# Two places each for normalised and swapped rotary tiles, with the cosine product beside the swap

### What does this kernel compute?

```python
def rms_norm(x, g):
    y = x32 * lax.rsqrt(jnp.mean(x32 * x32, axis=-1, keepdims=True) + EPS)
    return (y * g.astype(F32)).astype(x.dtype)

def rope(x):
    ...
    x1, x2 = x32[..., :half], x32[..., half:]
    return jnp.concatenate([x1 * cos - x2 * sin, x2 * cos + x1 * sin], axis=-1).astype(x.dtype)

def hybrid_layer(x, mem, ...):
    h = rms_norm(x, ln_g)
    u = jnp.einsum('bsd,de->bse', h, w_in)
    ...
    o_dl = dilated_mixture(rope(rms_norm(heads(q_dl, N_HEADS_DIL), qk_g[2])),
                           rope(rms_norm(heads(k_dl, N_HEADS_DIL), qk_g[3])),
                           heads(v_dl, N_HEADS_DIL)).reshape(B, S, W_DIL)
    ...
    merged = g[:, :, 0] * y_sb + g[:, :, 1] * y_fx + g[:, :, 2] * y_dl + g[:, :, 3] * y_mm
    return x + jnp.einsum('bsd,de->bse', merged, w_out)
```

### What does the change do?

`normed` gets a second place (in `o_norm`), the second place of `turned` moves to `inv_den`, and the cosine product is written to the last two slots of `probs` instead of over `normed`. The product stands in post3, beside the swap's transfers, where it waits only for `normed`; the sine product and the sum (post4) come at the end of the next tile, and the split (post5) in the middle of the tile behind that one. Half of the head sums and value transposes of the dilated branch and the memory go to the bank `acc1`. The value and memory tiles run post2 two tiles late instead of one, the memory's stages come later among the value tiles, and at the program's start the low halves of the first tokens are computed after, not before, the last tokens are copied.

```diff
             if h == 0:
-                for r in waiting[4]:
-                    add("post4", r)
-                waiting[5] += waiting[4]
-                waiting[4] = []
+                for r in waiting[5]:
+                    add("post5", r)
+                waiting[5] = []
...
                 for r in waiting[3]:
                     add("post3", r)
-                for r in waiting[5]:
-                    add("post5", r)
-                waiting[5] = []
-                waiting[4] += [r for r in waiting[3] if r.rope]
+                for r in waiting[4]:
+                    add("post4", r)
+                waiting[5] = waiting[4]
+                waiting[4] = [r for r in waiting[3] if r.rope]
                 waiting[3] = []
                 waiting[2].append(t)
...
-          [("mem_square",), ("mem_scale",)] + [("mem_t", c) for c in range(4)])
-    dense(pair_of("mk", MM) + pair_of("mv", MM))
+          [("room",)] * 5 + [("mem_square",), ("mem_scale",)] + [("mem_t", c) for c in range(4)], lag=2)
+    dense(pair_of("mk", MM) + pair_of("mv", MM), lag=2)
...
-        turned_of = [turned[:, :], probs[:, P_SLOTS - 1, :]]
+        normed_of = [normed[:, :], o_norm[:, :]]
+        turned_of = [turned[:, :], inv_den[:, :]]
...
+        in_other_bank = set([t.n for t in tiles if t.n in head_summed.n or t.n in v_turned.n
+                             if t.branch == DIL or t.kind in ("mk", "mv")][1::2])
...
+        def turn_place(t):
+
+            return A1 if t.n in in_other_bank else T
...
+        def rope_place(t):
+            return rope_tiles.index(t.n) % 2 if t.rope else 0
+
+        def normed_place(t):
+            return normed_of[rope_place(t)]
+
+        def cosine_place(t):
+            return probs[:, 1 + rope_place(t), :]
...
-                dve.wait_ge(x_placed, 4 * u + 4)
-                dve.wait_ge(params_in, 16 * DEPTH)
...
+            x_place(0)
+            x_place(1)
+            dve.wait_ge(x_placed, 4)
+            dve.wait_ge(params_in, 16 * DEPTH)
+            first_low(0, 0)
+            first_low(0, 1)
+            x_place(2)
+            x_place(3)
+            dve.wait_ge(x_placed, 8)
+            for kt in range(KT):
+                if kt >= 2:
+                    first_low(0, kt)
+                first_low(1, kt)
...
-                        dve.tensor_tensor(swapped, normed[:, :], swapped, ALU.add).then_inc(rope_done.sem, 1)
+                        dve.tensor_tensor(swapped, cosine_place(t), swapped, ALU.add).then_inc(rope_done.sem, 1)
...
-                    elif kind == "post4":
-                        t = s[1]
-                        pool.wait_ge(*halves_there(t))
-                        pool.tensor_tensor(normed[:, :], normed[:, :], rope[:, 0, :], ALU.mult).then_inc(cos_done.sem, 1)
+                    elif kind == "post3" and s[1].rope:
+                        t = s[1]
+                        pool.wait_ge(*normed_ready.of(t.n))
+                        pool.tensor_tensor(cosine_place(t), normed_place(t), rope[:, 0, :], ALU.mult).then_inc(cos_done.sem, 1)
```

### What does the profiler show before the change?

How to read it: one execution, slowest core, us unless ns; L and a number is a source line. 1 busy time by engine, 2 the same in 40 slices (tenths; PEclk the granted TensorE clock), 3 DMA queues, 4 the chain that set the end, 5 groups by cost and what they waited for, 6 DMA issues and landing times.

```text
span 1451.1 us, 17623 instructions
## 1 busy us (share of the span) xinstructions
PE 1352.4 (93%) x6234; PEld 1048.6 (72%) x6234; DVE 485.3 (33%) x765; ACT 664.3 (46%) x1233; POOL 687.0 (47%) x571
## 2 busy tenths in 40 slices
PE   7987999998899999999998789999889999999998
PEld 5655878765667688888876578778656677888876
DVE  3456240234422122223335553213433312222231
ACT  5334422367444454544444434225664445454441
POOL 3445631244323267767545566213432423776762
PEclk9998999999999999999999999999999999999999
DMA  7443331121222134434354334112122221444442
GB/s 214 122 102 94 88 73 37 37 51 44 52 50 59 44 96 109 115 100 117 98 156 120 95 88 109 30 31 51 44 51 52 52 64 50 108 113 105 106 116 87
DMA packets 210031, 120.78 MB, mean 83 GB/s; under 512 B 9752, under 2 KB 200472, under 8 KB 209944
## 3 DMA queue, kind: packets, MB, share of 16 engines
q1 hardware_dynamic: 209944, 119.66, 31.7%
HBM read 107.04 MB, written 6.29 MB: 78 GB/s over the span
## 4 chain that ended last, share of the span: by engine, by line
PE 74%; DVE 9%; ACT 7%; POOL 5%; issue 4%; DMA 1%; SPq 0%; DVEq 0%; ACTq 0%; POOLq 0%
PE dense L728 56%; PE score L728 9%; PE acc L728 3%; PE out L728 3%; POOL normed L1646 2%; POOL w_lo L1601 2%; ACT w_hi L1145 1%; DVE turned L1467 1%; DVE normed L1456 1%; PE turn L728 1%; DVE negmax L1509 1%; DVE raw L1409 1%; DVE probs L1467 1%; PE turn L863 1%; ACT dq_hi L1221 1%
## 5 line engine op out<-in xcount | busy, mean ns | idle before, releaser
L1601 POOL TENSOR_TENSOR w_lo<-w_raw,w_hi 128x512 fp32r<-128x512 f32 (+1 forms) x404 | 489.0, 1216 | 671.9 <-ACT w_hi L1145 627.1
L728 PE MATMUL dense<-h_hi,w_hi 128*128 128x512 f32 x1168 | 511.2, 438 | 25.5 <-DVE raw L1409 20.7
L728 PE MATMUL dense<-h_lo,w_hi 128*128 128x512 f32 x1168 | 467.2, 400 | 0.0
L728 PE MATMUL dense<-h_hi,w_lo 128*128 128x512 f32 x1168 | 466.7, 400 | 0.0
L728 PEld LDWEIGHTS dense<-h_hi,w_hi 128*128 128x128 f32 x1168 | 226.3, 194 | 98.8 <-DVE raw L1409 26.8
L728 PEld LDWEIGHTS dense<-h_lo,w_hi 128*128 128x128 f32 x1168 | 226.6, 194 | 54.3 <-issue 14.2
L1145 ACT ACTIVATE w_hi<-w_raw 128x512 fp32r<-128x512 f32 (+1 forms) x401 | 232.7, 584 | 66.4 <-PE dense L728 64.1
L728 PEld LDWEIGHTS dense<-h_hi,w_lo 128*128 128x128 f32 x1168 | 225.6, 193 | 50.6
L1407 DVE TENSOR_TENSOR sig<-dense,x_rstd_row 128x512 f32<-128x512 f32 x48 | 33.2, 692 | 212.0 <-issue 122.7
L1409 DVE TENSOR_TENSOR raw<-dense,x_rstd_row 128x512 f32<-128x512 f32 x80 | 55.1, 688 | 136.4 <-PE dense L728 107.9
L1198 ACT ACTIVATE sig<-sig 128x512 f32<-128x512 f32 x48 | 30.3, 632 | 125.9 <-DVE sig L1407 125.9
(11 more groups left out here) (252 smaller groups left out, 1901.4 us busy)
## 6 DMA issues: line engine op xcount, KB each, us to landing
w_raw<-in_w_in SPq DMA_DIRECT2D x292, 256.0 KB, 2.9
w_raw<-in_w_out SPq DMA_DIRECT2D x32, 256.0 KB, 2.8
x_scratch<-v_dil SPq DMA_DIRECT2D x16, 256.0 KB, 3.5
w_raw<-in_w_mem_kv SPq DMA_DIRECT2D x16, 256.0 KB, 2.8
v_dil<-x_scratch SPq DMA_DIRECT2D x16, 256.0 KB, 2.8
turned<-normed SPq DMA_DIRECT2D x48, 64.0 KB, 2.0
probs<-normed SPq DMA_DIRECT2D x48, 64.0 KB, 2.0
silu_z<-in_mem SPq DMA_DIRECT2D x4, 512.0 KB
```

What stands on the lines that cost most here:

```text
L728: return nc.tensor.matmul(o, lhsT, rhs, start=start, stop=stop, skip_group_check=True)
L1601: pool.tensor_tensor(w_lo[:, g % SPLIT_SLOTS, c], w_raw[:, g % RAW_SLOTS, c], f(w_hi[:, g % SPLIT_SLOTS, c]), ALU.subtract).then_inc(w_lo_ ...
```

### How long did it take before?

| | |
|---|---|
| median of 3 runs | 1451.46 us (1451.34 to 1453.76) |
| the profiled execution, and its span | 1452.88 us, 1451.1 us |
| TensorE busy (PE) | 1352.4 us, 93% |
| weight loads (PEld) | 1048.6 us, 72% |
| VectorE (DVE), ScalarE (ACT), GpSimd (POOL) | 485.3, 664.3, 687.0 us |
| mean granted TensorE clock | 0.971 |
| chain that ended last | PE 74%, DVE 9%, ACT 7%, POOL 5%, issue 4% |

### What did the forecast say?

The prediction took a loop of waits through GpSimd's cosine, VectorE's sum, normed and raw to set the rotary tiles' pace, no engine being full; 1451.5 - 43 (rotary tiles) - 2.5 (start) = 1406 us, 1393 to 1422 in 8 of 10 cases.

### Faster or slower?

Faster: a run takes 3.1% less time than it did.

The changed kernel takes 1407.79 us (median of 4, 1404.80 to 1409.33) against 1452.39 us of the kernel before (median of 4): a ratio of 0.969, 95% interval 0.9671 to 0.9709, so 44.6 us less. The profiled execution took 1407.69 us, with a span of 1405.9 us. TensorE is now busy 95% (93% before), its weight loads 74% (72%), VectorE 35% (33%), GpSimd 49% (47%), and the mean granted clock is 0.981 (0.971).

What follows compares the result with a forecast made beforehand.

Steps and rivals of the forecast that it cites:

- One place for `normed` holds the loop: Rotary tiles: the next tile's normed waits for VectorE's sum because there is one place; loop of 8.84 us per tile.
- The cosine and the sum leave the loop: Rotary tiles: second places and extra stage free the cosine from the swap and give the sum a whole tile.
- 6.9 us per tile, since VectorE and GpSimd take turns: Rotary tile estimate after the change: 6.1 us of alternating work plus waits, against 8.84 us before.
- 6.1 us of turns of GpSimd and VectorE: Rotary tile: GpSimd's 1.27 + 1.27 + 1.78 us plus three VectorE steps at some 0.6 us.
- price of 1.78 us for the cosine product: Rotary tile: GpSimd's cosine product counted at 1.78 us within the 6.1 us.
- 0.6 us for a VectorE step: Rotary tile: sine, sum and low half on VectorE counted at some 0.6 us each.
- 52 us in place of 43: Forecast gain of 43 us over two layers, from 1.95 us on each of eleven rotary tiles, 21 us a layer.
- The value tiles gain little: Value tiles: already near their 5.47 us of products, so little gain expected.
- 2.5 us at the start: Program start: first dense product waits until 17.95 us for low halves; moving eight, 3.3 us, saves 2.5 us once.
- The second bank does little: Head sums and value transposes: the second bank takes only small waits away.

### Why was the prediction right in its time and wrong in three of its steps?

**The main cause.** The change makes the kernel 44.6 us faster (1452.4 to 1407.8 us) because a rotary tile no longer waits for a loop through the orders of VectorE, GpSimd and ScalarE. The cosine product starts as soon as its tile is normalised and not behind the swap, and the sum has moved half a tile further back. Over the same eleven tiles a tile took 8.84 us before and 6.35 us after, which is TensorE's own 5.49 us of products and 0.86 us of head sum. From the first dense product to the memory's first it took 154.23 us before, 139.51 us with the later stages but the cosine late, 132.23 us with the early cosine but the old stages, and 127.23 us with both. The times go the same way: 1431.5, 1416.6 and 1407.8 us.

The granted clock isn't what made the gain. From 30 to 135 us it was 0.92 before and 1.00 after, but it was 0.98 with a second place for `normed` alone, where a tile still took 8.62 us, and 1.00 with the cosine late, where a turn took 7.42 us; and in the kernel before no matmul stands in the chain from 38 to 135 us.

**"One place for `normed` holds the loop": wrong.** The prediction gave the single place as the reason that a tile is normalised only behind the sum of the last one. With the second place alone, added to the kernel before, the time was 1448.7 us, 0.2% less; the changed kernel with a single place took 1407.8 us, as with two. The order in which VectorE meets the stages does the same without any shared place: the sum of one tile stood ahead of the next tile's normed. What the new order needs is only that the place comes free ahead of the sum, since the next tile's normed now stands ahead of it; the run with a single place frees it after the cosine and the swap, as the cosine product has a place of its own. The Trainium skill, "PSUM — Partial Sum Buffer", section "Engine vs sequencer instructions", says that the queues of ScalarE, VectorE and GpSimd are strictly first in, first out. The traces agree: with the second place alone, normed began at 72.54 us behind a sum that had begun at 70.92 us and took 1.70 us, and a tile still took 8.62 us.

**"The cosine and the sum leave the loop": right.** It needed both moves. With only one of them a shorter loop showed up in its place, with one turn of its chain in brackets: through ScalarE's high half, the weights and the cosine (7.42 us), or through the swap's issue and landing, the sine and the sum (6.96 us).

**"6.9 us per tile, since VectorE and GpSimd take turns": mis-sized, it is 6.35 us.** The turns are there, but they fit. VectorE's timeline of the changed kernel, one tile (start, duration, line, and the idle time before with what ended it):

```profile
74.14 0.69 DVE L1440 TENSOR_TENSOR raw<-dense,x_rstd_row 128x512 f32<-128x512 f32 x1 [0.39 <-PE dense L746]
74.75 0.70 DVE L1495 TENSOR_TENSOR inv_den<-inv_den,rope 128x512 f32<-128x512 f32 x1
75.48 1.67 DVE L1498 TENSOR_TENSOR inv_den<-probs,inv_den 128x512 f32<-128x512 f32 x1
77.86 1.00 DVE L1504 TENSOR_TENSOR dq_lo<-inv_den,dq_hi 128x512 fp32r<-128x512 f32 x1 [0.70 <-ACT dq_hi L1240]
79.17 0.75 DVE L1487 SCALAR_TENSOR_TENSOR o_norm<-raw,small,square 128x512 f32<-128x512 f32 x1 [0.31 <-ACT square L1234]
80.49 0.69 DVE L1440 TENSOR_TENSOR raw<-dense,x_rstd_row 128x512 f32<-128x512 f32 x1 [0.57 <-PE dense L746]
```

The five steps come to 0.69 + 0.70 + 1.67 + 1.00 + 0.75 = 4.81 us with the sum stretched and the low half somewhat, the waits for ScalarE to 0.70 + 0.31, and VectorE is done 0.57 us before TensorE's tile is. The prediction added up 6.1 us of turns of GpSimd and VectorE and put waits on top. Its price of 1.78 us for the cosine product already held some 0.5 us of a turn (1.29 us where VectorE's sine product doesn't start with it), and its 0.6 us for a VectorE step was 0.69 us at the least. Such a sum fits into TensorE's 6.35 us, and the waits didn't come on top. So rotary and value tiles gave 27.0 and 24.95 us, 52 us in place of 43.

**"The value tiles gain little" holds, but left out a cost behind them.** From the fourteenth `raw` of the layer to the memory's first product it took 37.04 us before and 37.23 us after. The two tiles of lag put the gate's product among the memory's short tiles, whose 24 products take 2.86 us. `raw` there has two places, and a memory tile can only take one once a gate tile has been multiplied. VectorE's waits of the changed kernel, 138 to 165 us (total, times, longest):

```profile
DVE raw L1443 <- POOL silu_z L1672: 10.3, 2, 5.3
```

From the memory's first product to the row maxima it takes 44.87 us instead of 38.71, and in the second layer 45.19 instead of 38.75. With the lag of one tile put back the stretch took 39.66 us and the kernel 1401.45 us. Some 1.2 of the 6.16 us go with the granted clock, 0.96 here against 1.00 before: with a single place for `normed`, the same lag and a clock of 1.00 the stretch took 43.66 us.

**"2.5 us at the start": 2.04 us.** The first dense product starts at 15.91 us and not 17.95. Two of the eight low halves, 0.88 us of 3.26, still stand ahead of the last tokens' copies.

**"The second bank does little": holds.** With one bank the time was 1410.4 us, and the rotary tiles ran as with two.

The predicted 1406 us and the measured 1407.8 us are close by luck, because errors cancel: some 9 us more from the rotary and value tiles, against 12.6 us lost at the memory's tiles, and 3.8 us less in the stretches behind them, in which TensorE was busy 3.64 us less with as many matmuls.

### What carries over to other kernels?

In a loop through several in-order engines, first write down what stands ahead of what on each engine; a second buffer frees nothing while the program's order repeats the same dependence. Move the operation that waits longest for no reason of its own (here a product that needed only the normalised tile), and ask which loop is the next longest, since each half of this change alone ended in one. A longer lag that suits long tiles has to be looked at again where short tiles follow with the same number of places.

### What did the runs show of the hardware?

GpSimd's cosine product (128x512, two inputs in SBUF) has no single price. Its durations (minimum, median, maximum in ns) in the kernel before, where VectorE's sine product starts with it, and in the changed kernel with sine, sum and split back in their old stages, where it starts beside `raw`, which reads a bank:

```profile
L1646 POOL TENSOR_TENSOR normed<-normed,rope x24: 1770/1793/1805, 43.5 to 848.5; 128x512 f32<-128x512 f32 x24
```

```profile
L1678 POOL TENSOR_TENSOR probs<-normed,rope x12: 1274/1288/1298, 36.3 to 803.0; 128x512 f32<-128x512 f32 x12
```

The product is 0.50 us longer beside the sine product, which itself takes 0.69 us, and VectorE's sum, 0.69 us at its shortest, takes 1.66 to 1.70 us when a GpSimd difference has just begun. The Trainium skill, "SBUF — State Buffer", section "Who interferes with whom", says that a VectorE instruction with two SBUF inputs contends with a GpSimd instruction that reads SBUF, and that the pair of ports which the two share is an exclusive lock. The traces agree with these prices, and `raw`, with one input in a bank, took 0.69 us beside a running GpSimd difference as well.
